# Two input buffers for a parameter builder, an earlier small store, and biases added by TensorE, in a two-layer trunk

**Trace summary.** One profiled execution on the slowest core, in us unless ns is written; L12 is line 12 of the kernel. 1 busy time (PEld: TensorE's weight loads), 2 busy tenths in 40 slices (PEclk: granted clock), 3 DMA queues, 4 the chain that ended last, 5 costly groups with the idle time before them and its releaser, 6 DMA issues. The chain is left out here.

```text
span 1273.6 us, 24408 instructions
## 1 busy us (share of the span) xinstructions
PE 985.5 (77%) x10318; PEld 692.3 (54%) x10318; DVE 561.1 (44%) x1158; ACT 325.9 (26%) x662; POOL 232.6 (18%) x245
## 2 busy tenths in 40 slices
PE   4789797978968838566778557469599999999994
PEld 1766586645635525344445356459475656565552
DVE  7743345434444546534444571753542222222224
ACT  1524333222312212111111141643322212221222
POOL 3000002022222202212221030000012333334220
PEclk8778997989989969777887877779689999999998
DMA  9857497799998986588669887766399898999994
GB/s 362 302 225 263 176 412 283 295 409 387 401 401 316 384 325 223 209 351 324 242 230 382 315 305 207 297 210 221 137 407 405 324 409 354 413 353 415 349 416 174
DMA packets 132236, 401.62 MB, mean 315 GB/s; under 512 B 32152, under 2 KB 67832, under 8 KB 108448
## 3 DMA queue, kind: packets, MB, share of 16 engines
q1 hardware_dynamic: 83360, 299.74, 61.2%
q0 software_dynamic: 28208, 61.02, 12.7%
q10 hardware_dynamic: 20560, 39.31, 8.3%
HBM read 468.70 MB, written 21.36 MB: 385 GB/s over the span
## 5 line engine op out<-in xcount | busy, mean ns | idle before, releaser
L2026 PE MATMUL PS<-moe_slots,moe_x_high 128*128 128x256 f32 x448 | 131.1, 321 | 45.2 <-DVE moe_slots L1921 36.8
L2026 PEld LDWEIGHTS PS<-moe_slots,moe_x_high 128*128 128x128 f32 x448 | 96.9, 216 | 60.7 <-DVE moe_slots L1921 37.7
L1977 DVE TENSOR_TENSOR moe_y_low<-PS,moe_y_high 128x512 fp32r<-128x512 f32 x112 | 75.9, 689 | 118.4 <-ACT moe_y_high L1839 108.6
L2026 PE MATMUL PS<-moe_slots,moe_x_low 128*128 128x256 f32 x448 | 126.1, 309 | 1.0 <-issue 1.0
L1839 ACT ACTIVATE moe_y_high<-PS 128x512 fp32r<-128x512 f32 x112 | 66.9, 597 | 208.7 <-PE PS L2141 208.7
L1825 POOL DMA_INDIRECT raw<-in_exp_gate_up,moe_extra_rows x64 | 65.8, 1028 | 294.2 <-PE PS L2091 279.5
L2026 PEld LDWEIGHTS PS<-moe_slots,moe_x_low 128*128 128x128 f32 x448 | 97.4, 217 | 3.0 <-issue 2.6
L2060 PE MATMUL PS<-moe_y_high,moe_slotsT 128*128 128x512 f32 x224 | 95.3, 425 | 2.9 <-DVE moe_y_low L1977 2.9
L1825 POOL DMA_INDIRECT raw<-in_exp_w_down,moe_extra_rows x64 | 66.9, 1045 | 127.2 <-PE PS L2141 112.6
L2060 PE MATMUL PS<-moe_y_low,moe_slotsT 128*128 128x512 f32 x224 | 89.5, 400 | 0.0
L1964 DVE SCALAR_TENSOR_TENSOR moe_hid<-moe_silu,moe_gate_columns,PS 128x128 f32<-128x128 f32 x56 | 19.5, 348 | 152.8 <-ACT moe_silu L1868 152.3
(11 more groups left out here) (487 smaller groups left out, 2000.9 us busy)
## 6 DMA issues: line engine op xcount, KB each, us to landing
moe_tile<-in_exp_gate_up SPq DMA_DIRECT2D x96, 1024.0 KB
moe_tile<-in_exp_w_down SPq DMA_DIRECT2D x96, 512.0 KB
raw<-in_exp_gate_up SPq DMA_DIRECT2D x32, 1024.0 KB
raw<-in_exp_w_down SPq DMA_DIRECT2D x32, 512.0 KB
part_slices<-in_ada_w SPq DMA_DIRECT2D x30, 512.0 KB
side_slices<-in_ada_w ACTq DMA_DIRECT2D x28, 512.0 KB
raw<-in_ada_w SPq DMA_DIRECT2D x8, 1024.0 KB, 10.8
s_into_state<-moe_columns ACTq DMA_DIRECT2D x16, 512.0 KB
```

The source lines that it names most:

```text
L1977: tt(Yl[:, at], PS[:, h, :], Yh[:, at].bitcast(F32), ALU.subtract).then_inc(s["y_low"], 1)
L2026: mm = pe.matmul(out, x[:, r, 2 * c + j, :], S[p % 2][:, r, :], start=(r == 0 and h == 0), stop=(r == 1 and h == 1), skip_group_check=True)
```

**Old kernel.**

| what | value |
|---|---|
| time, median of 3 runs | 1267.18 us (1260.11 to 1276.93) |
| the profiled execution's own time | 1275.4 us |
| its span | 1273.6 us |
| mean granted TensorE clock | 0.879 |
| PE busy | 985.5 us (77%) |
| DVE / ACT / POOL busy | 561.1 / 325.9 / 232.6 us |
| HBM traffic | 385 GB/s over the span |

**Task.**

```python
def adaln(cvec, w, b):                       # w (1024, 6144), b (6144)
    m = jax.nn.silu(cvec) @ w + b
    return [p[:, None, :] for p in jnp.split(m, 6, axis=-1)]

for l in range(DEPTH):
    sh_m, sc_m, g_m, sh_f, sc_f, g_f = adaln(c, ada_w[l], ada_b[l])
    h = x * (1.0 + sc_m) + sh_m
    out = attention(h) if l == 0 else s5(h)  # s5: h_t = lam_bar h_(t-1) + b_bar u_t, y_t = Re(c h_t) + d u_t
    x = layer_norm(alpha * x + g_m * out)
    h = x * (1.0 + sc_f) + sh_f
    x = layer_norm(alpha * x + g_f * moe(h))
```

**Patch.** Three things are changed. (1) The from-state inputs of the S5 builder (coefficients, powers, the B0 piece) have a second buffer from builder step 7 on, in memory that the into-state half has left by then; odd and even steps use the two in turn, and a step's end starts the load for two steps on instead of one. (2) In the attention block the copies of the turned queries and keys come ahead of the normalization's work on both copying engines, and SyncE issues the store of part 2 and the bias of part 3 ahead of the slices of part 3. (3) In the output projection's block the bias of two conditioning parts is added by one more product (a 0/1 matrix with 4 or 5 rows times the bias rows) in place of two GpSimd additions and their preparation; the two parts change places in the loads.

```diff
+def pick_constants():
+    out = np.zeros((8, P + 256), np.float32)
+    out[0:4, 0:P] = np.repeat(np.eye(4, dtype=np.float32), P // 4, axis=1)
+    out[4, :] = 1.0
+    return out
...
                         sp.wait_ge(kv_mm, 6)
                         project_out_holder.load(sp, 0)
+                        sp.wait_ge(r_ready, 3)
+                        part_store(sp, 2, rows, r_stored)
+                        part_bias(sp, 3, bias, bias_landed)
                         part_next(sp, 3)
-                        part_away(sp, 2)
-                        part_bias(sp, 3, bias, bias_landed)
+                        sp.wait_ge(r_stored, 32 * 3)
+                        part_columns(sp, 2, ffn0_columns)
...
-                        act.wait_ge(msq, 2)
-                        act.activation(rms[:, 2, :], rms[:, 1, :], ACT.Sqrt).then_inc(std, 1)
-
                         for q in (0, 2, 4):
                             act.wait_ge(a_turn, q + 1)
                             a_copy(act, q)
+                        act.wait_ge(msq, 2)
+                        act.activation(rms[:, 2, :], rms[:, 1, :], ACT.Sqrt).then_inc(std, 1)
...
                         part_out(dve, 0, 7)
+                        for q in (1, 3, 5):
+                            dve.wait_ge(a_turn, q + 1)
+                            a_copy(dve, q)
...
-                        for q in (1, 3, 5):
-                            dve.wait_ge(a_turn, q + 1)
-                            a_copy(dve, q)
                         atA.vector(dve)
...
             def load(self, sp):
                 for k in range(SIDE):
-                    part_slice(sp, 5, k, self.more[k], self.landed)
-                sp.wait_ge(self.zeroed, 2)
+                    part_slice(sp, 4, k, self.more[k], self.landed)
+                sp.dma_start(self.pick[:, :], t["pick"][:, 0:P]).then_inc(self.bias_landed, 16)
                 for n in range(2):
-                    part_bias(sp, 4 + n, self.bias[:, n, :], self.bias_landed)
+                    l, part = PARTS[4 + n]
+                    sp.dma_start(self.bias[0:4, n, :], t["ada_b"][l, part * D:(part + 1) * D].rearrange("(q n) -> q n", q=4)).then_inc(self.bias_landed, 16)
+                    sp.dma_start(self.bias[4:8, n, :], t["pick"][4:8, P:P + 256]).then_inc(self.bias_landed, 16)
                 for k in range(SIDE):
                     sp.wait_ge(part_used, SIDE * 3 + k + 1)
-                    part_slice(sp, 4, k, self.in0.ring[k], part_landed[k])
+                    part_slice(sp, 5, k, self.in0.ring[k], part_landed[k])
...
             def rest(self, pe):
...
+                pe.wait_ge(self.bias_landed, 16 * 5)
+                for n in range(2):
+                    if n == 0:
+                        pe.wait_ge(self.landed, 16 * SIDE)
+                    rows = 5 if PARTS[4 + n][1] in (1, 4) else 4
+                    for k in range(KD):
+                        if n:
+                            pe.wait_ge(part_landed[k], 16 * 5)
+                        part_product(pe, n, k, (self.in0.ring if n else self.more)[k], last=KD).then_inc(part_used, 1)
+                    pe.matmul(PS[:, n, 0:256], self.pick[0:rows, :], self.bias[0:rows, n, :], start=False, stop=True,
+                              skip_group_check=True).then_inc(self.made, 1)
...
             def scalar(self, act):
+                act.wait_ge(part_ready, 4)
+                act.wait_ge(self.made, 2)
                 for n in range(2):
-                    act.wait_ge(part_used, SIDE * (5 + n))
-                    act.activation(late_rows[:, n, :], PS[:, n, 0:256], ACT.Copy).then_inc(self.copied, 1)
-
-            def gpsimd(self, pool):
...
-                    pool.tensor_tensor(late_rows[:, n, :], late_rows[:, n, :], self.bias[:, n, :], ALU.add).then_inc(part_ready, 1)
+                    act.activation(late_rows[:, n, :], PS[:, n, 0:256], ACT.Copy).then_inc(part_ready, 1)
...
+            DOUBLE = 7
...
+                self.CP2, self.B02 = at(2560, 256 + PFW), at(2560 + 256 + PFW, 256)
...
+            def second(self, m):
+                return m >= self.DOUBLE and (m - self.DOUBLE) % 2 == 0
+
             def load_f(self, eng, m):
-                eng.dma_start(self.CP[:, 0:256], t["s5_c"][:, m, :]).then_inc(self.f_in, 16)
-                eng.dma_start(self.CP[:, 256:], pf_d[:, m, :]).then_inc(self.f_in, 16)
+                cp, landed = (self.CP2, self.f_in2) if self.second(m) else (self.CP, self.f_in)
+                eng.dma_start(cp[:, 0:256], t["s5_c"][:, m, :]).then_inc(landed, 16)
+                eng.dma_start(cp[:, 256:], pf_d[:, m, :]).then_inc(landed, 16)
...
             def traffic(self, act, i):
...
                 if m is not None:
                     act.wait_ge(self.f_built, 2 * m + 2)
                     act.dma_start(f_d[:, m, :], self.FT[m % 2]).then_inc(self.f_stored[m % 2], 16)
-                    if m + 1 < NAT:
+                    if m + 1 < self.DOUBLE:
                         self.load_f(act, m + 1)
                         self.load_b(act, m + 1)
+                    if self.DOUBLE <= m + 2 < NAT:
+                        self.load_f(act, m + 2)
+                        self.load_b(act, m + 2)
...
             def from_state(self, dve, f):
                 m, h = divmod(f, 2)
-                cp = self.CP
+                cp, b0_of, f_in, b_in, same = self.inputs(m)
...
-                    dve.wait_ge(self.b_in, 16 * (m + 1))
+                    dve.wait_ge(b_in, 16 * same)
...
-                    dve.wait_ge(self.f_in, 32 * (m + 1))
+                    dve.wait_ge(f_in, 32 * same)
```

More of the change, by code:

```diff
@@ L1222, in __init__ @@
                 self.more = [more[:, j, :] for j in range(SIDE - REQ)] + [in0.proj[:, r, 0:D] for r in range(REQ)]
-                self.bias = sb("part_late_bias", [P, 2, 256], F32, scope)
-                self.zeroed, self.landed, self.bias_landed = sem("part_late_bias_zeroed"), sem("part_more_landed"), sem("part_late_bias_landed")
-                self.copied, self.raised = sem("part_rows_copied"), sem("part_bias_raised")
+                self.bias = sb("part_late_bias", [8, 2, 256], F32, scope)
+                self.pick = sb("part_bias_pick", [8, P], F32, scope)
+                self.landed, self.bias_landed, self.made = sem("part_more_landed"), sem("part_late_bias_landed"), sem("part_late_rows_made")
             def load(self, sp):
                 for k in range(SIDE):
-                    part_slice(sp, 5, k, self.more[k], self.landed)
-                sp.wait_ge(self.zeroed, 2)
+                    part_slice(sp, 4, k, self.more[k], self.landed)
+                sp.dma_start(self.pick[:, :], t["pick"][:, 0:P]).then_inc(self.bias_landed, 16)
                 for n in range(2):
-                    part_bias(sp, 4 + n, self.bias[:, n, :], self.bias_landed)
+                    l, part = PARTS[4 + n]
+                    sp.dma_start(self.bias[0:4, n, :], t["ada_b"][l, part * D:(part + 1) * D].rearrange("(q n) -> q n", q=4)).then_inc(self.bias_landed, 16)
+                    sp.dma_start(self.bias[4:8, n, :], t["pick"][4:8, P:P + 256]).then_inc(self.bias_landed, 16)
                 for k in range(SIDE):
                     sp.wait_ge(part_used, SIDE * 3 + k + 1)
-                    part_slice(sp, 4, k, self.in0.ring[k], part_landed[k])
+                    part_slice(sp, 5, k, self.in0.ring[k], part_landed[k])
             def store(self, sp):
@@ L1335, in _ @@
                             parts.scalar(act)
-                        @block.gpsimd
-                        def _(pool):
-                            parts.gpsimd(pool)
                         @block.vector
@@ L1453, in __init__ @@
                 self.f_in, self.b_in, self.f_built, self.f_stored = sem("s5_f_inputs"), sem("s5_b0_landed"), sem("s5_f_built"), pair("f_stored")
+                self.f_in2, self.b_in2 = sem("s5_f_inputs_second"), sem("s5_b0_landed_second")
                 self.e0_step, self.k_mm, self.k_out = sem("s5_e0_step"), sem("s5_taps_multiplied"), sem("s5_taps_out")
@@ L1461, in load_e, with inputs @@
                 eng.dma_start(self.EI[a % 2][:, 64:192], t["s5_bn"][:, a, :]).then_inc(self.e_in[a % 2], 16)
+            def second(self, m):
+                return m >= self.DOUBLE and (m - self.DOUBLE) % 2 == 0
             def load_f(self, eng, m):
-                eng.dma_start(self.CP[:, 0:256], t["s5_c"][:, m, :]).then_inc(self.f_in, 16)
-                eng.dma_start(self.CP[:, 256:], pf_d[:, m, :]).then_inc(self.f_in, 16)
+                cp, landed = (self.CP2, self.f_in2) if self.second(m) else (self.CP, self.f_in)
+                eng.dma_start(cp[:, 0:256], t["s5_c"][:, m, :]).then_inc(landed, 16)
+                eng.dma_start(cp[:, 256:], pf_d[:, m, :]).then_inc(landed, 16)
             def load_b(self, eng, m):
-                eng.dma_start(self.B0, t["s5_b0"][:, m, :]).then_inc(self.b_in, 16)
+                b0, landed = (self.B02, self.b_in2) if self.second(m) else (self.B0, self.b_in)
```

(9 more changed lines are left out.)

**Forecast.** The prediction took weight loads at 380 GB/s to set the pace of layer 0's MoE second half once the builder waits went. Sum: 1267 - 33 - 4 = 1230 us; it predicted 1231 us, range 1214 to 1248.

**After the run.** Change in run time: -3.1%.

The changed kernel takes 1230.14 us (median, 1228.28 to 1231.75) against 1272.06 us for the kernel before in the same comparison (1260.11 to 1277.72): ratio 0.969, 95% interval 0.9646 to 0.9733. The profiled execution's span is 1229.5 us after 1273.6, and TensorE's mean granted clock 0.897 after 0.879.

The account below looks back on a forecast made before the run.

Parts of the forecast that it names:

- That the waits were on the path: Second half of layer 0's MoE: VectorE waits 40.4 and 12.7 us for builder inputs; TensorE's gather products queued behind wait 26.2 us.
- nearly all of the wait goes: Layer 0's MoE, second half: two builder buffers from step 7 on start each load a step earlier, removing nearly all the wait.
- not all of the wait becomes time: Layer 0's MoE, 577 to 725 us: 43.8 MB at 380 GB/s need 115 of 148 us, so the gain is 33 us.
- would then set the pace: Same MoE stretch: the weights, whose loads the products release, would set the pace at 115 us for 43.8 MB.
- The blocks ahead: Attention, ahead of the MoE: about 3 us from the earlier store and 1 us from the copies, 4 us in the sum.
- Copying queries and keys first: Attention block: copying queries and keys first should give 1 us.
- The earlier store: End of attention: the store ahead of the slices gives about 3 us back, where TensorE idles 5.3 us until 154.5 us.
- the prediction's fear that part would return: After the earlier store: the slices start later, so part of the gain may return as a wait for them.
- The biases by TensorE: Output projection's block: taking two GpSimd additions off its end gains nothing.
- The reason given: For the biases' zero gain: the normalization closes that block anyway.

**Why the prediction was right.**

The main cause: the builder's second input buffer took a wait off VectorE on which TensorE's work hung in the long steps of the MoE's second half. It is worth 33 to 34 us of the 38 to 42 that the change brings (42 and 38 us by the two medians of the kernel before, 1272.1 and 1268.5). With the buffer taken back alone the kernel took 1264.2 us against 1230.1; with the buffer put alone into the kernel before it took 1242.8 against 1275.8, 33 us less.

**That the waits were on the path.** The prediction read from the list of waits that VectorE's product stands before TensorE's gather products in VectorE's own order, so the wait is TensorE's too. This held: without the second buffer VectorE waits some 73 us for builder inputs in nine steps, and TensorE's gather products 26.2 us behind it; with it, the latter wait is gone and the steps 20, 22 and 24 fall from 21 to 22 us to 11. That "nearly all of the wait goes" did not hold: 27.6 of the 73 us stay.

**That not all of the wait becomes time (33 us forecast).** The size held: nine steps fell from 156.2 to 120.5 us, 35.7 us, of 45.4 us of waits taken away (73.0 - 27.6). The mechanism was half right, and the size is in part luck. The prediction divided the bytes of the stretch by the 380 GB/s of layer 1's loop, as if the DMA set every step's pace. That rate was no limit of the DMA: TensorE was busy 143 of 152 us in that loop, and the DMA reached 408 to 415 GB/s here. With 10 MB of weights left out, seven of the nine steps kept their 11 to 13 us: TensorE sets those, busy 11 to 12 us a step at full granted clock. The DMA's bytes come due at the end, where the last two steps take 19.1 and 18.1 us at 408 to 415 GB/s: with the 10 MB left out the first of them fell to 10.9 us, the second only to 16.4, so what sets the last one's length stays open. The prediction also weighed its term against the 45.7 us of TensorE's idle time alone; in fact idle time gave 28.1 us (45.7 to 17.6), and 7.9 came from busy time (110.3 to 102.4), with the granted clock at 0.93 in place of 0.82. That term it left out. The step of the prediction that was loose is that the weights "would then set the pace": two bounds lie close together here (46.6 MB at the 408 to 415 GB/s of the stretch's end need 112 to 114 us; nine steps at TensorE's 11.9 need 107), which is why a sum by one of them came out near.

**The blocks ahead (4 us forecast).** Together they brought 4.3 us: the changed kernel with one builder buffer took 1264.2 us against 1268.5, ratio 0.9964 (0.9943 to 0.9986). The pieces were sized wrongly in their place, though, and the sum hides it: that it came out at 4 is luck. Copying queries and keys first was forecast at 1 us; the attention is 69.0 us long with it and 76.8 without, with TensorE's idle time ahead of the scores down from 4.5 to 0.7 us and the granted clock through the scores at 1.00 in place of 0.50. In two runs with the copies first the clock fell to 0.50 all the same, from 81 to 92 us, and the attention took 71.0 us. The earlier store brought 3.9 us at the barrier that ends attention, near the 3 forecast, and the prediction's fear that part would return held: the next block, the output projection, took 49.3 us against 44.9 with the store put back, and it now ends with SyncE waiting 5 us for another small store issued behind weights. Yet with the copies put back the time stayed at 1230.0 us, and with the store put back at 1228.2 (both with the builder's second buffer). For the store the 4.4 us account for that; where the lead of the copies goes, or whether the runs (6 to 8 us of uncertainty) only fail to show it, stays open. A pair of traces shows it shrink from 7.4 us to 0.3 along the MoE's loop, but with all the early parts taken out the lag of 7.2 us at the loop's first step is still 10.0 at its last.

**The biases by TensorE (nothing forecast).** With GpSimd's additions put back the ratio to the kernel before was 0.9666 against 0.969. That is no difference that can be measured, though 2 to 3 us would not show. The reason given was another one than the trace shows: in the changed kernel it is not the normalization that closes the block (it ends at 183.9 us), but that store (SyncE goes on at 186.5).

What stays open: whether the parts ahead add to the buffer or are swallowed beside it. The buffer alone had ratio 0.9734 (0.9673 to 0.9795) and the whole change 0.969 (0.9646 to 0.9733); the intervals overlap.

**What to carry to other kernels.**

Where a busy engine waits for a small input in each step of a loop, look at what stands behind that wait in the engine's own order: a second buffer there pays for the wait of the engine behind it, not only for its own. Price it against every floor of the stretch (bytes at the rate that the chip reaches elsewhere, and the other engine's busy time at full clock), and add what a higher granted clock takes off the busy time. Look at the loop's end for what the DMA could not keep up with. A small store moved ahead in a queue moves what stands behind it back: look at the end of the next block before the gain is added to the sum. Gains smaller than the scatter of the runs are not settled by single traces either.

**What the runs showed of the hardware.**

A small load on one queue was slow beside large ones on another. In the kernel before, ScalarE's queue issued 128 and 70 KB for the builder behind its own 512 KB store, while SyncE's queue issued 4 MB of weights, and VectorE went on 13 us later (timeline):

```profile
651.74 2.38 SPq L1683 DMA_DIRECT2D moe_tile<-in_exp_gate_up  x4
651.84 0.33 ACTq L1486 DMA_DIRECT2D s_from_state<-G  x1
652.21 0.45 ACTq L1464 DMA_DIRECT2D moe_columns<-in_s_c  x1
652.69 0.53 ACTq L1465 DMA_DIRECT2D moe_columns<-s_power_pack  x1
...
665.97 0.69 DVE L1585 TENSOR_TENSOR G<-moe_columns 128x512 f32<-128x512 f32 x1 [12.70 <-issue]
```

After the same store and loads, issued at 605.5, 639.3 and 712.5 us, the wait was 1.7, 3.1 and 1.5 us; from the issue to VectorE's product the DMA's share was 0.51 to 0.74 there, and 0.92 to 1.01 for the six waits of 8 to 12.7 us. The Trainium skill, "DMA: Bandwidth & Descriptors", section "Issuing engines are not separate DMA queues", says that transfers of all issuing engines run on the same 16 DMA engines and interleave; these 13 us agree with that. The store ahead in the same queue stands there in the short waits too, so alone it does not account for them.

TensorE's granted clock fell to its lower level (0.50, 1.2 GHz) through the scores in all three kernels with 4.5 us of idle time ahead of them. It also fell in two of the five with 0.7 us of idle time, with the store put back and with the additions by GpSimd put back, the copies first in both (windows of the former):

```profile
79.00:81.00 2.00, 2.00 (x15) 1.85 (x15) 1.73 (x7) 1.49 (x2) 0.00 (x0) 0.91 1.04 420
81.00:92.00 11.00, 8.86 (x37) 6.10 (x40) 5.49 (x12) 5.49 (x28) 0.00 (x0) 0.50 0.66 235
```

So the same instructions ran at either level in this place: the fall came each time after 4.5 us of idle time, and twice without them, after 2 us in which TensorE was busy throughout. The attention then took 71.0 us in both, in place of 69.0.
